# Hybrid decoder block on 8 cores: copies of transposed norm tiles alternate between two engines, and the first loads are requested in another order

## The edit

Of the 32 copies from PSUM into `hT`, the odd tiles' go from ScalarE to VectorE, with a semaphore for each of the two engines, on which TensorE's waits are split. SyncE requests x tiles 0 and 1 ahead of the broadcast norm gain `gB`, and the seven small constants behind x tile 7, where they stood behind tile 3. Nothing else is changed.

```diff
@@ pe_attn: ring, kq_job (and the same two waits in pe_step, with k for i)
                 elif k0 == "n":
-                    pe.wait_ge(S["n_hT"], i0 + 1)
+                    pe.wait_ge(S[f"n_hT{i0 % 2}"], i0 // 2 + 1)
...
                 if h == 0:
-                    pe.wait_ge(S["n_hT"], 4 * i + 4)
+                    pe.wait_ge(S["n_hT0"], 2 * i + 2)
+                    pe.wait_ge(S["n_hT1"], 2 * i + 2)
@@ act_attn
-                if x >= LAG:
-                    ti = x - LAG
+                ti = x - LAG
+                if ti >= 0 and ti % 2 == 0:
                     act.wait_ge(S["n_tr"], ti + 1)
                     act.activation(out=hT[:, :, ti * 128:(ti + 1) * 128],
                                    in_=psb(RB[("n", ti)])[:, 0:1024].rearrange("p (k t) -> p k t", k=8),
-                                   func=AF.Copy).then_inc(S["n_hT"], 1)
+                                   func=AF.Copy).then_inc(S["n_hT0"], 1)
@@ dve_attn
                 if LAG - 2 <= x < 32 + LAG - 2:
                     norm_xn(x - LAG + 2)
+                ti = x - LAG
+                if ti >= 0 and ti % 2 == 1:
+                    dve.wait_ge(S["n_tr"], ti + 1)
+                    dve.tensor_copy(out=hT[:, :, ti * 128:(ti + 1) * 128],
+                                    in_=psb(RB[("n", ti)])[:, 0:1024].rearrange("p (k t) -> p k t", k=8)).then_inc(
+                                        S["n_hT1"], 1)
@@ sp_main
-        sp.dma_start(out=gB, in_=attn_g.partition_broadcast(128)).then_inc(S["gB_in"], 16)
         for ti in range(32):
             b = ti % 8
             if ti >= 8:
                 sp.wait_ge(S["n_xn"], ti - 7)
             sp.dma_start(out=xt[b], in_=x_seq[ti * 128:(ti + 1) * 128, :]).then_inc(S[f"x_in{b}"], 16)
-            if ti == 3:
+            if ti == 1:
+                sp.dma_start(out=gB, in_=attn_g.partition_broadcast(128)).then_inc(S["gB_in"], 16)
+            if ti == 7:
                 sp.dma_start(out=gq_s, in_=qg.rearrange("o d -> d o")).then_inc(S["c_in"], 16)
...
```

More of the change, by code:

```diff
@@ L100 @@
     "h_oh h_qe h_qg h_rl h_rs h_s1 h_s2 h_s3 h_sg h_sm h_sn h_sq h_st h_te h_v h_vt h_z h_zl km kmf kq_ln "
[L101 to L104, removed]
+    "kq_mm kq_ones kq_out kq_rs kq_sq m_ma m_mb m_mg m_mm m_th n_hT0 n_hT1 n_rstd n_sq n_tr n_var n_xn "
+    "o_hT o_mm o_rstd o_sq o_tr o_var o_x1 o_xn v_mm v_out wf_in wg2_in wi_in wk_in wo_in wq2_in wq_in "
+    "wv_in fg_in0 fg_in1 fg_in2 fg_in3 fu_in0 fu_in1 fu_in2 fu_in3 o_st0 o_st1 x1_st0 x1_st1 x1_st2 "
+    "x1r_in0 x1r_in1 x_in0 x_in1 x_in2 x_in3 x_in4 x_in5 x_in6 x_in7 xres_in0 xres_in1 xres_in2 "
 ).split()
@@ L577, in pe_step @@
                 if h == 0:
-                    pe.wait_ge(S["n_hT"], 4 * k + 4)
+                    pe.wait_ge(S["n_hT0"], 2 * k + 2)
+                    pe.wait_ge(S["n_hT1"], 2 * k + 2)
                 if k >= 1:
```

## The computation

```python
def reference(x, attn_norm_g, w_in, ...):
    h = rmsnorm(x, attn_norm_g)                       # (4, 4096, 1024)
    proj = h @ w_in
    hq, hf, hi, hg, aq, ak, av, gl = split(proj)
    y_hg = hgrn2_mix(hq, hf, hi, hg, lb, hg_out_norm_g) @ w_branch_hg
    qh, kh = rmsnorm(aq per head, q_norm_g), rmsnorm(ak per head, k_norm_g)
    att = moba_attention(qh, kh, av per head, rel_bias_table)   # blocks of 256, top 3
    y_at = att @ w_branch_attn
    gates = sigmoid(gl)
    x = x + (gates[0] * y_hg + gates[1] * y_at) @ w_out
    h2 = rmsnorm(x, ffn_norm_g)
    return x + (silu(h2 @ w_ffn_gate) * (h2 @ w_ffn_up)) @ w_ffn_down

def rmsnorm(x, g):
    return x * rsqrt(mean(x * x, -1) + 1e-6) * g
```

## Baseline

| what | value |
|---|---|
| time, median of 3 | 2125.66 us (2125.5 to 2126.27) |
| profiled execution, its time | 2125.61 us |
| its span (slowest core; all cores 2114.0 to 2124.1) | 2124.1 us |
| busy over the span: TensorE, VectorE, ScalarE, GpSimd | 1907.8, 989.9, 972.8, 440.9 us |
| 0 to 36 us: TensorE, VectorE, ScalarE busy; granted clock | 4.62, 8.02, 12.96 us; 1.00 |
| 36 to 50 us | 10.07, 6.62, 7.38 us; 0.88 |
| 50 to 160 us | 72.97, 67.95, 80.38 us; 0.81 |
| 160 to 200 us | 33.38, 25.40, 18.06 us; 0.97 |

### Its profile

How to read it: one execution, slowest core, us unless ns; L and a number is a source line. 1 busy time by engine, 2 the same in 40 slices (tenths; PEclk the granted TensorE clock), 3 DMA queues, 4 the chain that set the end, 5 groups by cost and what they waited for, 6 DMA issues and landing times.

```text
span 2124.1 us, 44033 instructions; the slowest of 8 cores (2114.0 to 2124.1 us)
## 1 busy us (share of the span) xinstructions
PE 1907.8 (90%) x15777; PEld 1209.2 (57%) x15952; DVE 989.9 (47%) x2268; ACT 972.8 (46%) x1868; POOL 440.9 (21%) x662
## 2 busy tenths in 40 slices
PE   3768988988988988989988988899999999999999
PEld 2446756756756766757766666544444444444444
DVE  3665465465466565565565565321125433433111
ACT  4775755755755755756666656511114311111000
POOL 3332212212212221211221212233323111010000
PEclk9879999999999999999999999999999999999999
DMA  9311201201202201201210210534329477441233
GB/s 208 111 49 19 22 1 19 22 1 19 22 1 19 22 6 15 22 4 17 22 14 7 21 12 6 65 40 38 35 23 282 100 91 89 40 40 11 89 114 105
DMA packets 166851, 97.89 MB, mean 46 GB/s; under 512 B 142192, under 2 KB 148976, under 8 KB 166640
## 3 DMA queue, kind: packets, MB, share of 16 engines
q0 software_dynamic: 143984, 42.48, 21.0%
q1 hardware_dynamic: 22656, 52.58, 7.6%
HBM read 120.73 MB, written 16.78 MB: 65 GB/s over the span
## 4 chain that ended last, share of the span: by engine, by line
PE 74%; DVE 8%; issue 7%; ACT 5%; DMA 3%; POOL 1%; another core or an unknown queue 1%; SPq 1%; DVEq 0%; ACTq 0%; POOLq 0%
PE ps L1306 7%; PE ps L1325 7%; PE ps L1301 7%; PE ps L520 6%; PE ps L501 5%; PE ps L582 4%; PE ps L428 4%; PE ps L630 4%; PE ps L455 3%; PE ps L486 3%; PE ps L1128 3%; PE ps L1124 3%; PE ps L1137 3%; PE ps L1132 3%; PE ps L495 2%
## 5 line engine op out<-in xcount | busy, mean ns | idle before, releaser
L700 ACT ACTIVATE arena<-ps 128x512 bf16<-128x512 f32 x576 | 328.0, 588 | 208.7 <-PE ps L501 185.6
L520 PE MATMUL ps<-arena 128*128 128x129 bf16 x2240 | 223.2, 222 | 8.3 <-ACT arena L700 7.5
L520 PEld LDWEIGHTS ps<-arena 128*128 128x128 bf16 x2240 | 171.6, 99 | 81.0 <-issue 18.9
L501 PE MATMUL ps<-arena,ident 128*128 128x512 bf16 x496 | 189.7, 382 | 0.0
L486 PE MATMUL ps<-arena 128*128 128x256 bf16 x576 | 158.8, 276 | 25.2 <-DVE arena L829 18.2
L1016 POOL TENSOR_SCALAR arena<-arena 128x128 bf16<-128x128 f32 x256 | 93.8, 383 | 405.1 <-DVE arena L905 350.4
L1301 PE MATMUL ps<-hT,arena 128*128 128x512 bf16 x692 | 166.9, 382 | 4.0 <-DVE ohgT L1346 3.3
L1306 PE MATMUL ps<-hT,arena 128*128 128x512 bf16 x688 | 166.1, 381 | 0.8
L1335 ACT ACTIVATE arena<-ps 128x512 f32<-128x512 f32 x88 | 52.5, 598 | 248.9 <-PE ps L1301 248.9
L582 PE MATMUL ps<-hT,arena 128*128 128x512 bf16 x464 | 137.6, 394 | 15.9 <-ACT hT L692 11.7
L428 PE MATMUL ps<-hT,arena 128*128 128x512 bf16 x485 | 124.6, 399 | 25.4 <-ACT hT L692 11.3
(11 more groups left out here) (190 smaller groups left out, 3537.3 us busy)
## 6 DMA issues: line engine op xcount, KB each, us to landing
arena<-w_in POOLq DMA_DIRECT2D x72, 256.0 KB, 8.2
attT<-x_seq SPq DMA_DIRECT2D x16, 512.0 KB, 5.4
ohgT<-x_seq SPq DMA_DIRECT2D x16, 512.0 KB, 5.4
hT<-x_seq SPq DMA_DIRECT2D x16, 512.0 KB, 10.3
out<-hT SPq DMA_DIRECT2D x16, 512.0 KB, 8.6
hT<-out SPq DMA_DIRECT2D x32, 256.0 KB, 2.8
out<-hT SPq DMA_DIRECT2D x32, 256.0 KB, 2.2
arena<-w_ffn_gate POOLq DMA_DIRECT2D x22, 256.0 KB, 4.4
```

Of the source, the lines that this page charges most:

```text
L501: mm = pe.matmul(ps2(bank), ident[:, n:n + 1].broadcast_to([128, 128]), maskT[:, q0:q0 + 256].unsqueeze(1).broadcast_to([128, 2, 256]), st ...
L520: mm = pe.matmul(O[:, qi * 130:qi * 130 + 129], P[:, c:c + 128], Vaug[:, 2 * n + r_, 0:129], start=(n == 0 and r_ == 0 and qi == 0), stop= ...
L700: act.activation(out=PT[u % 3][:, 0:w], in_=PS[RB[("u", u)]][:, 0:w], func=AF.Exp).then_inc(S["a_exp"], 1)
```

## Expected

Behind the first 160 us TensorE sets the pace in fixed order, so gains at the start should reach the end nearly whole. Sum: 2125.7 - 8 (start) - 3 (copies) = 2114.7 us; predicted 2114.5 us, range 2106 to 2122.

## Timing with the edit

Change in run time: +0.38%.

The changed kernel is slower: 2133.47 us against 2124.57 us for the kernel before on the same chips; the ratio is 1.0038, 95% interval 1.0025 to 1.005, about +8 us. (Some executions of most kernels here were disturbed and far longer; the medians count them in, the ratios leave them out, and without its two the changed kernel's median is 2132.5 us.) The profiled execution took 2133.02 us, its slowest core 2131.5 us (cores 2119.6 to 2131.5).

The account below looks back on a forecast made before the run.

Parts of the forecast that it names:

- an earlier start: Start: about 4 to 6 us from constants and main loop, about 3 to 4 us from weights no longer late: 8 us.
- the copies: 50 to 160 us: sixteen of 32 copies leave ScalarE, which sheds about 13 us while VectorE takes 9; counted as 3 us.
- so I count 3 us: Copies, 50 to 160 us: a chain through all engines, with VectorE becoming the fuller one, so 3 us gained, not 13.
- the last needed constant: Start: last constant ScalarE and VectorE need lands at about 33 us, not 26.0, behind 2 MB more of x.
- TensorE had by then done more: Start: by the time the constants land, TensorE has done its first key and gate products.
- no longer come late: Start: last branch weights, requested some 14 us earlier, no longer come late; about 3 to 4 us gained.
- The strongest way to the other side: Constants land after 37 us, and VectorE, awaiting transposes, delays key norms and scans more than copies free: 2128 us.

## Looking back

### Why the prediction was wrong

It forecast 2114.5 us, faster, from two terms: 8 us from an earlier start and 3 us from the copies. The kernel got about 8 us slower. Both terms had the wrong sign: with the odd copies moved alone the kernel took 1.0040 times the time before (2130.77 against 2123.66 us), with the requests changed alone 1.0020 times (2128.27 us).

**Main cause: which copies moved.** A key projection of 512 tokens waits for the copies of four tiles, and the last of the four is an odd tile. The change gave just the odd tiles to VectorE, where each copy stands in a fixed list behind the scaling of a later tile (1.27 us, and itself waiting for GpSimd's factor), behind casts and other work. In one four of the changed kernel the transposes ended at 88.6 us and the last copy began at 94.1. With the odd copies on VectorE as the only change the kernel took 1.0040 times the time before (interval 1.0016 to 1.0065); with the even tiles on VectorE, as many copies, it took 0.9954 (0.9933 to 0.9975), and put into the whole change the even tiles gave 0.9971 (0.9959 to 0.9983) where the odd gave 1.0038. TensorE's key projections waited for copies 11.3 to 13.7 us before, 13.8 to 16.0 in the changed kernel and 6.2 to 8.3 with the even tiles on VectorE. The norm stage, from the recurrence's first value product to attention's gate products, took 123.4, 125.8 and 112.3 us in these three. With the even tiles on VectorE some waits still end with VectorE's copy, so it is not that ScalarE must have the last one: in the same four as above, the last copy began 1.9 us after the transposes had ended and not 5.5.

**The copies' unit costs were right, the reckoning from them was not.** The prediction priced a copy at 1.01 us on ScalarE and 0.67 on VectorE; the new ones took 0.684. The Trainium skill's "VectorE: DVE Perf Modes", section "Why PSUM operands drop a tier", lets a bf16 copy out of PSUM run at up to twice the pace of a float32 one; the trace agrees, with 1024 bf16 elements in 0.684 us and 512 float32 elements in 0.69. ScalarE's load did fall by some 15 us in 50 to 160 us. But busy time was not what bounded the stage; the place of four copies in two fixed lists was. The step that failed is "so I count 3 us": it took a share of the load shifted for a gain and never asked which copy ends a projection's wait. In its place came a loss of 7 us with these copies moved alone. The same copies with the other parity gained 8 us by the medians (2115.6 against 2123.66), 0.46% by the ratio.

**The start: the constants came when foreseen, the weights did not.** The prediction had the last needed constant at about 33 us, and the main loop, which began at about 36 us, some 3 us earlier. VectorE went on behind its wait for the constants at 33.3 us, against 36.65 before, as the median over eight cores; on the slowest cores it gained nothing (35.34 against 35.10). TensorE had by then done more, as foreseen: 11.51 us of matmuls in the first 36 us, against 4.62. The next step failed: that the recurrence's last weights, asked for earlier, "no longer come late", 3 to 4 us. The first of them, those of the query projection, were asked for at 23.66 us instead of 35.88 and landed at 50.0 us instead of about 46.3: 26.4 us in flight and not 10.4. TensorE, whose list puts their product ahead of the next transposes, stood still for 11.72 us, and the granted clock of 36 to 50 us was 0.59 instead of 0.88. The first product with them came no earlier, at 48.85 us against 48.7 as the median over eight cores, so nothing of the lead was left. With the requests alone changed, that wait was 12.0 us on the slowest core and the time 1.0020 times that before (1.0003 to 1.0038). With x tile 8 and those behind it held until the weights had landed, the wait was at most 2.9 us and the first value product began at 45.6 instead of 56.5 us. Before, x tiles 8 to 11 were asked for at 21 to 24 us, well ahead of these weights, and only tiles 12 to 15 beside them; in the changed kernel all eight, 512 KB each, were asked for from 28 to 44 us, while the weights were in flight. The Trainium skill's "DMA: Bandwidth & Descriptors", section "Queues, rings and completion order", has each DMA engine take turns between the queues, a packet at a time; the landing times of the weights, 10.4 us with four x tiles asked for beside them and 26.4 with eight, go with it, but no run here shows the turns themselves. The DMA share of the stretches up to 50 us is 1.0 or more in both kernels, so a transfer brought forward puts another back; the prediction counted only the bytes ahead of the constants, and let the weights through for nothing.

**The strongest way to the other side was named, in part.** It had VectorE, waiting in its order, hold up key norms, and the constants land after 37 us. The constants did not. Key norms were later: TensorE's waits for them, 14.2 to 15.2 us over 50 to 165 us before, were 17.3 to 17.4 us in the changed kernel. With the key norm put ahead of the copy, and the requests as before, these waits were back at 14.2 us, and the kernel took 1.0018 times the time before (1.0002 to 1.0035) instead of 1.0040. So this rival is a part of the loss, about half of it by the middle values of two intervals that overlap; the waits for the copy itself stayed at 16.3 to 17.9 us.

**The clock** follows the waits and makes them dearer. In the changed kernel it was 0.57 from 94.9 to 101 us, behind a stand of 6.33 us, and eight 512-column matmuls took 3.57 us; with the even tiles on VectorE one such group behind a stand of 0.16 us took 1.89 us. The mean over 50 to 160 us and eight cores was 0.826 before, 0.829 changed and 0.884 with the even tiles on VectorE. So it does not tell the changed kernel from the one before in the norm stage, but goes with what the other parity gains; how much of the gain is the clock's was not measured apart. In 160 to 200 us it was 0.978 before and 0.924 changed, and the step from the gate products to the first masked product took 11.4 us instead of 10.0.

Left open: of the 7.5 us by which the median span of the cores was longer, 2.9 us lie behind 192 us, in code that is the same, and the two parts alone (1.0040 and 1.0020) add up to more than the whole measured (1.0038); their intervals allow for it.

### What to carry to other kernels

When work is split between two engines with fixed lists, ask first which piece ends the consumer's wait, where that piece would stand in each list, and what would stand behind it; here turning the parity of one test was worth 15 us by the medians, 0.40% slower against 0.46% faster by the ratios. Where the DMA engines are full, as in the first 50 us here, an earlier request for one transfer can be a later landing for another: list what is asked for ahead of it and behind it, and hold back what is not needed yet. And a busy share says how much work an engine has, not how late a single piece of it is.

### What the runs showed of the hardware

A 256 KB weight load's time to land went from a median of 14.1 to 26.4 us on the slowest cores (from 11.3 to 14.6 us, to 20.1 to 26.6, over all eight), with about as many bytes moved in the first 60 us (12.12 and 11.85 MB); what differed is when these loads and the x tiles around them were asked for. VectorE copied 1024 bf16 elements per partition out of PSUM in 0.684 us against ScalarE's 1.012. SyncE's list stood 14.61 us at the request behind the strided 8 KB constant, with eight x tiles asked for ahead of it, and 8.67 us with four; why it stands there no run shows. In the stretch of 36 to 50 us, in most of which TensorE stood still, the granted clock was 0.59, close to the lower of its two levels, 1.2 of 2.4 GHz.
